# Two of the four channel blocks of the convolution's output product as split float32r products

**Profile.** The page is one execution under the profiler, slowest core; times in us unless marked ns, Lnnn a source line. Parts: engine busy times, 40 slices in busy tenths (PEclk is TensorE's granted clock), DMA queues, the critical chain, the costliest instruction groups (busy, mean ns, idle before and its releaser), DMA issues. The chain is left out here.

```text
span 2722.7 us, 46975 instructions
## 1 busy us (share of the span) xinstructions
PE 2586.2 (95%) x16292; PEld 1715.5 (63%) x16294; DVE 1987.3 (73%) x3029; ACT 1553.3 (57%) x2634; POOL 858.9 (32%) x1053
## 2 busy tenths in 40 slices
PE   8999999999999989999999988999999699999988
PEld 6766888987999944655556665455545444454433
DVE  4976953676998268888877746674553789999968
ACT  2133888754577656888878967521110156666646
POOL 3422433222423300224343314111330133343336
PEclk9999999999999999999999999999999699999999
DMA  3311433231454432200210139734742498888877
GB/s 125 109 54 62 139 111 124 60 83 40 121 147 134 132 117 78 79 26 17 75 55 28 23 116 311 253 132 150 249 159 87 155 364 345 339 322 327 324 247 286
DMA packets 241727, 415.60 MB, mean 153 GB/s; under 512 B 31284, under 2 KB 156988, under 8 KB 232586
## 3 DMA queue, kind: packets, MB, share of 16 engines
q1 hardware_dynamic: 176978, 252.38, 28.0%
q0 software_dynamic: 26160, 85.89, 9.2%
q10 hardware_dynamic: 38416, 75.08, 7.4%
HBM read 319.93 MB, written 97.44 MB: 153 GB/s over the span
## 5 line engine op out<-in xcount | busy, mean ns | idle before, releaser
L557 PE MATMUL p_ps_acc<-p_x_hi,p_w_hi 128*128 128x352 f32 (+2 forms) x1480 | 527.0, 356 | 1.7 <-DVE p_x_lo L861 1.7
L557 PE MATMUL p_ps_acc<-p_x_lo,p_w_hi 128*128 128x352 f32 (+2 forms) x1480 | 518.0, 350 | 0.0
L557 PE MATMUL p_ps_acc<-p_x_hi,p_w_lo 128*128 128x352 f32 (+2 forms) x1480 | 517.8, 350 | 0.0
L902 DVE SCALAR_TENSOR_TENSOR g_shared<-g_late,p_taps,g_shared 128x1024 f32<-128x1024 f32 x360 | 435.1, 1236 | 8.5
L557 PEld LDWEIGHTS p_ps_acc<-p_x_hi,p_w_hi 128*128 128x128 f32 (+1 forms) x1480 | 275.9, 186 | 50.7 <-issue 21.6
L557 PEld LDWEIGHTS p_ps_acc<-p_x_lo,p_w_hi 128*128 128x128 f32 (+1 forms) x1480 | 276.1, 187 | 26.6 <-issue 0.5
L3596 PE MATMUL e_ps_G<-l_wgu,e_xT 128*32 x656 | 291.5, 598 | 1.4 <-ACT e_xT L3660 1.0
L557 PEld LDWEIGHTS p_ps_acc<-p_x_hi,p_w_lo 128*128 128x128 f32 (+1 forms) x1480 | 275.6, 186 | 27.0
L3596 PE MATMUL e_ps_G<-g_late,e_xT 128*32 128x512 f32 x1312 | 291.3, 597 | 0.0
L3596 PE MATMUL e_ps_G<-g_shared,e_xT 128*32 128x512 f32 x656 | 291.2, 597 | 0.0
L480 POOL CAST p_w_hi<-g_late 128x1024 fp32r<-128x1024 f32 x74 | 97.8, 1321 | 599.9 <-PE p_ps_acc L557 580.4
(11 more groups left out here) (645 smaller groups left out, 5579.4 us busy)
## 6 DMA issues: line engine op xcount, KB each, us to landing
g_late<-in_w_in_dram SPq DMA_DIRECT2D x72, 512.0 KB, 4.2
l_wgu<-in_w_gate_dram SPq DMA_DIRECT2D x32, 1024.0 KB
l_wgu<-in_w_up_dram SPq DMA_DIRECT2D x32, 1024.0 KB
l_wd<-in_w_down_dram SPq DMA_DIRECT2D x30, 1024.0 KB, 12.1
yb<-e_y ACTq DMA_DIRECT2D x41, 512.0 KB, 7.8
featT<-p_stage ACTq DMA_DIRECT2D x28, 528.0 KB
featT<-p_stage ACTq DMA_DIRECT2D x28, 512.0 KB
g_late<-featT SPq DMA_DIRECT2D x54, 256.0 KB, 5.5
```

The costliest lines, as they stand in the source:

```text
L557: m = nc.tensor.matmul(bank(n, tb)[0:rows, 0:width], wp[:, slot, k, 0:rows], xp[:, k, at], start=(k == 0 and i == 0), stop=(k == KD - 1 an ...
L902: ch.mark(nc.vector.scalar_tensor_tensor(dst, src, wt, dst, ALU.mult, ALU.add))
```

**Starting point.**

- runs: 2720.89, 2727.81, 2730.49 us; median 2727.81
- profiled execution: 2724.46 us, span 2722.7 us
- busy over the span: PE 95%, DVE 73%, ACT 57%, POOL 32%
- 970 to 1475 us (slots with B): PE 475.73, DVE 424.07, ACT 394.74, POOL 144.85 us busy of 505; PE clock 0.98
- loads of the branch's weights: 32, 256 KB, 3.0 us to landing
- VectorE's subtraction of a split in the projection, 128x512: 681 ns

**Task.**

```python
def conv_branch(u_hist, conv_w, conv_b, ln_g, ln_b, w_conv_out):
    y = lax.conv_general_dilated(u_hist, conv_w[:, None, :], ...) + conv_b      # causal, depthwise, width 31
    y = jax.nn.silu(layer_norm(y, ln_g, ln_b))
    return jnp.einsum('bsc,cd->bsd', y, w_conv_out)                             # (2048, 512) x (512, 1024)
...
    y_attn = jnp.einsum('bsa,ad->bsd', attend(...), w_attn_out)                 # top-256 keys by an indexer, then softmax attention
    mix = jnp.einsum('bsd,de->bse', g_conv * y_conv + g_attn * y_attn, w_out)
```

**Change tried.** The first two channel blocks of weights and tokens are split: a rounded float32r part and the remainder. TensorE computes the other two blocks in float32 first, then three float32r products for each split block (high by high, low by high, high by low). GpSimd splits the weights of each branch in its own slot; VectorE splits the tokens of each block of 512 behind four slots. The weights are loaded in two parts. Buffers of the attention's output, of its turned forms and of the branch's result become single, and a branch's result is stored one slot later on ScalarE's queue than its copy. Three branches change slots.

```diff
-BRANCH_SLOTS = [0, 1, 2, 3, 4, 5, 6, 7, 8, 10, 11, 12, 14, 15, 18, 19, 23, 27, 31, 32, 33, 34, 35, 36, 37, 38, 39, 40, 41, 43, 44, 45]
+BRANCH_SLOTS = [1, 2, 3, 4, 5, 6, 7, 8, 10, 11, 12, 14, 15, 18, 19, 20, 23, 27, 31, 32, 33, 34, 35, 36, 38, 39, 40, 41, 43, 44, 45, 46]
+ROUND_AFTER = {0: 0, 9: 1, 22: 2, 37: 3}
...
-        wc_blk = ph.sb("wc_blk", [P, CB, P])
-        conv_b = ph.sb("conv_b", [P, 2, 512])
+        wc_blk = [c.late[:, (i + 1) * T - 2 * P:(i + 1) * T].rearrange("p (k f) -> p k f", k=2) for i in range(2)]
+        y_hi, y_lo = (ph.sb(n, [P, 2, 512], F32R) for n in ("y_hi", "y_lo"))
+        wc_hi, wc_lo = (ph.sb(n, [P, 2, P], F32R) for n in ("wc_hi", "wc_lo"))
+        conv_b = ph.sb("conv_b", [P, 512])
...
-        o_raw = ph.sb("o_raw", [P, 2, 4, P])
-        o_sb = ph.sb("o_sb", [P, 2, 4, P])
+        o_raw = ph.sb("o_raw", [P, 4, P])
+        o_sb = ph.sb("o_sb", [P, 4, P])
...
                 def branch(i):
                     n = at.turns["c", i]
                     bank_free(n)
-                    pe.wait_ge(y_loaded, 16 * (i // 8 + 1))
-                    pe.wait_ge(wc_loaded, 16 * (i + 1))
-                    for k in range(CB):
-                        m = nc.tensor.matmul(ps_t[n % 3][:], wc_blk[:, k, :], y_blk[:, k, :], start=(k == 0), stop=(k == CB - 1))
+                    pe.wait_ge(y_loaded, 16 * (i // KD + 1))
+                    pe.wait_ge(wc_loaded, 32 * (i + 1))
+                    for k in range(2):
+                        nc.tensor.matmul(ps_t[n % 3][:], wc_blk[1][:, k, :], y_blk[:, 2 + k, :], start=(k == 0), stop=False)
+                    pe.wait_ge(y_split, i // KD + 1)
+                    pe.wait_ge(wc_split, i + 1)
+                    for k in range(2):
+                        nc.tensor.matmul(ps_t[n % 3][:], wc_hi[:, k, :], y_hi[:, k, :], start=False, stop=False)
+                        nc.tensor.matmul(ps_t[n % 3][:], wc_lo[:, k, :], y_hi[:, k, :], start=False, stop=False)
+                        m = nc.tensor.matmul(ps_t[n % 3][:], wc_hi[:, k, :], y_lo[:, k, :], start=False, stop=(k == 1))
                     m.then_inc(t_full, 1)
...
                 def keep_branch(i):
                     n = at.turns["c", i]
-                    if i >= 2:
-                        act.wait_ge(conv_stored[i % 2], 16 * (i // 2))
+                    if i:
+                        act.wait_ge(conv_stored[(i - 1) % 2], 16 * ((i - 1) // 2 + 1))
                     act.wait_ge(t_full, n + 1)
-                    nc.scalar.copy(conv_b[:, i % 2], ps_t[n % 3][:]).then_inc(t_kept, 1)
+                    nc.scalar.copy(conv_b[:], ps_t[n % 3][:]).then_inc(t_kept, 1)
                     load_branch(i + 1)
-                    store_branch(i - 1)
...
                     keep_turned(g, 0)
+                    if g - 1 in BRANCH_AT:
+                        store_branch(BRANCH_AT[g - 1])
...
+                def split_tokens(q):
+
+                    raw = y_blk[:, 0:2, :]
+                    dve.wait_ge(y_loaded, 16 * q + 16)
+                    nc.vector.tensor_copy(y_hi[:], raw).then_inc(y_rounded, 1)
+                    dve.wait_ge(y_rounded, q + 1)
+                    nc.vector.tensor_tensor(y_lo[:], raw, y_hi[:].bitcast(F32), ALU.subtract).then_inc(y_split, 1)
...
+                    if g in ROUND_AFTER:
+                        split_tokens(ROUND_AFTER[g])
...
+                def split_weights(i):
+
+                    pool.wait_ge(wc_loaded, 32 * (i + 1))
+                    nc.gpsimd.tensor_copy(wc_hi[:], wc_blk[0]).then_inc(wc_rounded, 1)
+                    pool.wait_ge(wc_rounded, i + 1)
+                    nc.gpsimd.tensor_tensor(wc_lo[:], wc_blk[0], wc_hi[:].bitcast(F32), ALU.subtract).then_inc(wc_split, 1)
...
                 for g in range(NSLOT):
                     for i in range(-1, 6):
+                        if i == 1 and g in BRANCH_AT:
+                            split_weights(BRANCH_AT[g])
                         for kind, j, nth in GPSIMD_WORK.get((g, i), []):
```

More of the change, by code:

```diff
@@ L1249 @@
 TENSOR_ORDER = [row.split() for row in """
-S0 T0 T1 D0 D1 B V
+S0 T0 T1 D0 D1 V
 T0 T1 S0 V D0 D1 B
@@ L1269 @@
 T0 S0 T1 B V
-S0 T0 T1 U V
+S0 T0 T1 U B V
 S0 T0 T1 O V
@@ L1286 @@
 T0 S0 T1 U D0 V D1 B
-S0 T0 T1 O D0 V D1 B
-T0 T1 S0 B D0 D1 V
+S0 T0 T1 O D0 V D1
+T0 T1 S0 D0 D1 V B
 S0 T0 T1 S1 B V
@@ L1295 @@
 S0 T0 T1 S1 O B V
-S0 T0 T1 S1 V
+S0 T0 T1 S1 V B
 S0 T0 T1 S1 V
@@ L1400, in attend_prompt @@
     with Phase(nc, "q_") as ph:
-        oT_st = ph.sb("oT_st", [P, 2, 4, P])
+        oT_st = ph.sb("oT_st", [P, 4, P])
         q_st, qi_st = query_tiles(c)
@@ L1440, in attend_prompt @@
             ph.sem(n) for n in ("max_ready", "exp_done", "t_full", "t_kept", "pv_done", "o_done", "v_chain", "g_chain"))
-        y_loaded, wc_loaded = ph.sem("y_loaded"), ph.sem("wc_loaded")
+        y_loaded, y_rounded, y_split, wc_loaded, wc_rounded, wc_split = (
+            ph.sem(n) for n in ("y_loaded", "y_rounded", "y_split", "wc_loaded", "wc_rounded", "wc_split"))
         v_loaded = [ph.sem(f"v_loaded{i}") for i in range(len(V_CUTS))]
@@ L1489, in _ @@
                             sp.dma_start(c.oT[r0:r0 + P, rows_at(t)].rearrange("(r d) t -> d r t", d=HD),
-                                         oT_st[x * HD:(x + 1) * HD, t % 2, 2 * group:2 * group + 2, :]).then_inc(oT_stored[t % 2], 16)
+                                         oT_st[x * HD:(x + 1) * HD, 2 * group:2 * group + 2, :]).then_inc(oT_stored[t % 2], 16)
                     if t == SAMPLES_AT:
@@ L1545, in turn_raw @@
                     for b in range(4):
-                        m = nc.tensor.transpose(ps_t[n % 3][:, b * P:(b + 1) * P], o_raw[:, t % 2, b, :], c.ident[:])
+                        m = nc.tensor.transpose(ps_t[n % 3][:, b * P:(b + 1) * P], o_raw[:, b, :], c.ident[:])
                     m.then_inc(t_full, 1)
@@ L1553, in turn_out @@
                     for b in range(4):
-                        m = nc.tensor.transpose(ps_t[n % 3][:, b * P:(b + 1) * P], o_sb[:, t % 2, b, :], c.ident[:])
+                        m = nc.tensor.transpose(ps_t[n % 3][:, b * P:(b + 1) * P], o_sb[:, b, :], c.ident[:])
                     m.then_inc(t_full, 1)
@@ L1631, in keep_raw @@
                     act.wait_ge(pv_done, 8 * t + 8)
-                    if t >= 2:
-                        act.wait_ge(t_full, at.turns["u", t - 2] + 1)
-                    nc.scalar.copy(o_raw[:, t % 2], ps_o[:]).then_inc(o_kept, 1)
+                    if t:
+                        act.wait_ge(t_full, at.turns["u", t - 1] + 1)
+                    nc.scalar.copy(o_raw[:], ps_o[:]).then_inc(o_kept, 1)
                 def keep_out(t):
                     n = at.turns["o", t]
-                    if t >= 2:
-                        act.wait_ge(oT_stored[t % 2], 64 * (t // 2))
+                    if t:
+                        act.wait_ge(oT_stored[(t - 1) % 2], 64 * ((t - 1) // 2 + 1))
                     act.wait_ge(t_full, n + 1)
-                    nc.scalar.copy(oT_st[:, t % 2], ps_t[n % 3][:].rearrange("p (b q) -> p b q", q=P)).then_inc(t_kept, 1)
+                    nc.scalar.copy(oT_st[:], ps_t[n % 3][:].rearrange("p (b q) -> p b q", q=P)).then_inc(t_kept, 1)
                 def exp(g, x):
@@ L1660, in load_branch @@
                 def load_branch(i):
[L1661 to L1664, removed]
+                    if i == 4 * KD:
+                        return
+                    if i % KD == 0:
+                        act.dma_start(y_blk[:], c.yT[:, (i // KD) * 512:(i // KD) * 512 + 512].rearrange("(k p) t -> p k t", p=P)).then_inc(y_loaded, 16)
+                    for part in range(2):
+                        rows = c.inp["w_conv_out"][0][part * 2 * P:(part + 1) * 2 * P, i % KD * P:(i % KD + 1) * P]
+                        act.dma_start(wc_blk[part], rows.rearrange("(k p) f -> p k f", p=P)).then_inc(wc_loaded, 16)
                 def store_branch(i):
-                    if i >= 0:
-                        act.wait_ge(t_kept, at.kept[at.turns["c", i]])
-                        act.dma_start(c.aT[(i % 8) * P:(i % 8 + 1) * P, (i // 8) * 512:(i // 8) * 512 + 512], conv_b[:, i % 2]).then_inc(conv_stored[i % 2], 16)
+                    act.wait_ge(t_kept, at.kept[at.turns["c", i]])
+                    act.dma_start(c.aT[(i % 8) * P:(i % 8 + 1) * P, (i // 8) * 512:(i // 8) * 512 + 512], conv_b[:]).then_inc(conv_stored[i % 2], 16)
                 def keep_branch(i):
                     n = at.turns["c", i]
-                    if i >= 2:
-                        act.wait_ge(conv_stored[i % 2], 16 * (i // 2))
+                    if i:
+                        act.wait_ge(conv_stored[(i - 1) % 2], 16 * ((i - 1) // 2 + 1))
                     act.wait_ge(t_full, n + 1)
-                    nc.scalar.copy(conv_b[:, i % 2], ps_t[n % 3][:]).then_inc(t_kept, 1)
+                    nc.scalar.copy(conv_b[:], ps_t[n % 3][:]).then_inc(t_kept, 1)
                     load_branch(i + 1)
-                    store_branch(i - 1)
```

(7 more changed lines are left out.)

**Forecast.** TensorE, busy 475.7 of 505 us, was taken to set the prompt attention's pace. About 19 us saved (products, load waits, clock), less 8 us for added work, gave 2717 us, range 2705 to 2731.

**Outcome.** The kernel now needs 1.3% more time.

The kernel takes 2762.25 us (2752.35 to 2767.06) where it took 2725.01 us in the runs beside it: ratio 1.0131, 95% interval 1.0114 to 1.0148, slower by about 37 us. The profiled execution has a span of 2759.7 us against 2722.7.

What follows compares the result with a forecast made beforehand.

Steps and rivals of the forecast that it cites:

- A branch gets 0.33 us shorter: Branch products in prompt attention: four float32 passes (1.72 us) become six float32r products (1.39), saving 0.33 us a branch.
- The 10.5 us for 32 branches: Prompt attention: the 0.33 us saved on TensorE per branch, over 32 branches, counted as mostly shortening the stage.
- The moved slots take away the 7.0 us of waits for loads, and the clock's fall with them: A slot without a branch between token blocks should remove TensorE's three weight waits, 7.0 us, and 1.7 us from lower clock.
- GpSimd needs 1.0 us for a split: GpSimd's weight split, between threshold-search steps that VectorE and ScalarE wait for, was to take about 1.0 us a branch.
- VectorE's token splits cost 8 us: VectorE rounds and subtracts four token blocks in the attention, about 2 us each, 8 us in all.
- The single buffers make no wait: Output buffers made single are reused a slot or more later, so no wait was expected there.
- The step that failed: Took 8 us back for GpSimd's splits, VectorE's token splits, ScalarE's 32 more loads and the single buffers together.
- The strongest way to the other side: Every split holds up the threshold search and this reaches TensorE: 32 us against 19, 2741 us; chance of slower 0.13.

**Why the prediction was wrong.**

The main cause: TensorE waits for the split weights, because the split stands in GpSimd's in-order work behind steps of the threshold search that wait for VectorE or ScalarE. With the split ahead of the search in three slots of 64 alone, the kernel went from 2762.25 to 2732.51 us and the attention from 696.3 to 669.6 us (664.8 before the change); with it ahead in all slots the kernel took 2728.96 us, 1.0001 of the time before.

- **A branch gets 0.33 us shorter: right.** Where nothing holds it up it takes 3.37 us instead of 3.70. The 10.5 us for 32 branches are TensorE's time, though, and not the stage's. With all products in float32 and the rest of the change kept, the attention took 664.2 us; with split products, and the weights split for the first branch alone so that no wait for them is left, 661.8: 2.4 of 10.5. Between these two TensorE was busy 9.9 us less in the attention (619.3 to 609.4), but its waits from 960 to 1530 us grew from 34.7 to 42.8 us. Two of them stand right behind token splits on VectorE and grew from 0.22 to 1.83 and from 3.34 to 6.55 us, 4.8 of the 8.1 us. So a stage in which TensorE is busy 94% did not give back all that TensorE saved; I had charged that to no term of the sum.
- **The moved slots take away the 7.0 us of waits for loads, and the clock's fall with them: the waits went, the gain did not come.** With the slots moved and everything in float32 the attention took 664.2 us against 664.8 before the change. A branch is also what TensorE does while the others are behind: in the slot that lost its branch TensorE waited 3.26 us for ScalarE and then 3.34 us for VectorE.
- **GpSimd needs 1.0 us for a split: right as busy time** (397 + 728 ns at the median). Its work, without TensorE waiting for it, lengthened the attention by 7.0 us.
- **VectorE's token splits cost 8 us: right as busy time** (694 + 1226 ns, four times, 7.7 us), but with three of the four taken out, and the weights still late, the attention got only 1.4 us shorter. What they cost once the weights come in time was not tried by itself; the 4.8 us of longer waits above are the nearest figure.
- **The single buffers make no wait: right.** With them and no split the kernel measured 1.0008 of the time before.
- **The step that failed** is the one that took 8 us back for all that the change adds. It priced the split by how long it lasts, and looked for its harm in the midpoints that it might delay. TensorE's own wait for the split stood at nothing in the sum, and it cost 27.5 us: that much shorter was the attention when TensorE did not wait for the splits while GpSimd still made them. What counted was when the split ends. A slot's split is queued behind that slot's search step, which needs a range from VectorE or a count from ScalarE, and GpSimd was idle for 15.6, 16.6 and 9.3 us in front of that step in slots 8, 10 and 11. TensorE waited 6.50, 8.57 and 5.34 us there, 20.4 in all, and ran at a lower clock behind each wait; 26.7 us of attention came back when those three splits were moved. Only about 2.6 of the 20.4 us are GpSimd's idle time. The rest is GpSimd's step and split themselves, which in these slots lasted longer than elsewhere, beside VectorE's operations: 4.46 us for a cast of 0.40 at the worst (last section).
- **The strongest way to the other side**, that every split holds up the search, 32 us in all, was named with about the right size and the wrong mechanism: that path measured 7.0 us (the splits made, but not waited for, against the weights split once), and TensorE's direct wait for the split 27.5 us.

The attention's 31.5 us add up: -0.6 for the slots and buffers (664.8 to 664.2), -2.4 for the products and token splits (to 661.8), +7.8 for GpSimd's splits ahead of the search (to 669.6), +26.7 for their place in its order (to 696.3). The kernel lost about 37 us; the few us left over lie in the mix of the branches, which varies between the profiles by more than that (410.6 to 421.2 us), and stay open. Each step of the sum is a difference of two single executions, so the small ones are not shown by it; and how the 7.8 us of GpSimd's splits reach TensorE was not followed up.

**What to carry to other kernels.**

When work is given to an engine with idle time, read in the trace what that engine is waiting for at the place where the work is put: an in-order engine that is 32% busy can still keep TensorE waiting for 8.57 us, because the new work stands behind someone else's wait and is made beside another engine's long operation. Put a producer ahead of such waits and as soon as its own input has landed; here that was one index in one line, and worth 30 us. And a product that fills a gap is not free to be moved or shortened: look at what its engine does in the slot once the product is gone.

**What the runs showed of the hardware.**

The cast of 128x256 on GpSimd takes 397 ns and took 4457 ns in one place. VectorE's timeline there, and around slot 11, after the change:

```profile
1076.70 1.75 DVE L1837 TENSOR_TENSOR_SCAN g_early<-q_few 128x768 f32<-128x768 bf16 x1
...
1079.94 4.45 DVE L1837 TENSOR_TENSOR_SCAN a_keys<-q_sure,q_edge 128x2048 f32<-128x2048 bf16 x1
...
1096.20 2.35 DVE L1839 SCALAR_TENSOR_TENSOR q_edge<-a_keys,q_need,q_edge 128x2048 bf16<-128x2048 f32 x1
1098.59 1.25 DVE L1841 TENSOR_TENSOR q_sure<-q_sure,q_edge 128x2048 bf16<-128x2048 bf16 x1
```

The cast began at 1080.12 us and ended at 1084.58, 0.2 us behind the scan's end at 1084.39: it lasted as long as the scan let it. With three splits moved, a midpoint of one element in each partition, 0.38 us otherwise, fell under the same scan and took 4.38 us, and the scan 4.43. The Trainium skill, "SBUF — State Buffer", section "Who interferes with whom", says that a VectorE instruction with two SBUF inputs contends with a GpSimd instruction that reads SBUF, that the port pair they share is an exclusive lock, and that issue order decides who blocks. The trace agrees: the scan reads two tiles, the cast started 0.18 us behind it, and it ended just behind the scan's end.

It is not the only place. After the change the search step in slot 10, 0.33 us with three splits moved, took 1.78 us and ended 0.13 us behind the scan that began at 1076.70. In slot 11 a midpoint took 2.45 us and a cast 1.34 us; they ended 0.26 us behind the VectorE operations that began at 1096.20 and 1098.59. Taken over slots 8, 10 and 11, GpSimd's steps and splits lasted about 11.7 us longer than the same operations elsewhere (0.33 and 0.39 us for the two parts of a step, 0.40 and 0.73 for a split), out of TensorE's 20.4 us of waits. That is an estimate from the timelines. No run took VectorE's operations away, and a split that is moved also leaves their neighbourhood, so their share in the loss was not tried by itself.
